# Layer 1 attention in eight units of two query tiles and one block, with the division in the turning

## The diff under test

The four groups become eight units u. A unit is one block (u % 2) of two query tiles, so four heads' rows: the two heads of each tile, in different halves of the rows. Scores alternate between the halves, and each half has its own bank; the stationary read is 128 queries wide, of which 65 are used, so the query buffer gets 64 columns of padding that GpSimd sets to zero. Turning is a matmul of the unnormalised exponentials with `rden`, a diagonal of reciprocals made by VectorE, which takes the place of the multiply over all probabilities. The weighted sums of the two heads of a tile go to different halves of the output partitions. `st` has four buffers, one for each of four units. On TensorE the order is scores u + 2, turning u, weighted sum u - 1. Half of the k of output tiles 0 and 1 is multiplied ahead of the turning of unit 7, and of tile 2 ahead of its weighted sum; the output projection has eight banks, and its wait for `y_out` goes. The masked bias is one operation in each of eight tiles. Scores 0 and 1 follow projection tiles 4 and 5.

```diff
-        st = view("soft", ha_at, 13520, 2 * 2 * GQ * KB).rearrange("p (q c) -> p q c", q=2)
+        st = view("soft", ha_at, 13520, 4 * GQ * KB).rearrange("p (q c) -> p q c", q=4)
...
-        qT = view("q_own", s_at, 7184, KT * OWN).rearrange("p (k c) -> p k c", k=KT)
-        vtok = view("v_tokens", s_at, 8224, 2 * 512).rearrange("p (j b c) -> p j b c", j=2, b=2)
-        pT = view("probs_turned", s_at, 9248, 2 * 4 * W).rearrange("p (q j b c) -> p q j b c", q=2, j=2, b=2)
+        q_wide = view("q_own", s_at, 7184, KT * OWN + 64)
+        qT = q_wide[:, 0:KT * OWN].rearrange("p (k c) -> p k c", k=KT)
+        vtok = view("v_tokens", s_at, 8288, 2 * 512).rearrange("p (j b c) -> p j b c", j=2, b=2)
+        pT = view("probs_turned", s_at, 9312, 2 * 2 * W).rearrange("p (q j c) -> p q j c", q=2, j=2)
+        rden = view("root_den", s_at, 10352, 2 * W).rearrange("p (q c) -> p q c", q=2)
...
-        def two_banks(b, step):
-            return ps.rearrange("p (b x) -> p b x", x=512)[:, b:b + step + 1:step, 0:W]
-        def attended(rows, t, half):
-            return o1[rows, GQ * t:GQ * t + GQ, half, :].rearrange("p r (b c) -> p b r c", b=2)
+        def attended(u, part):
+            at = GQ * (u // 4) + 2 * (u // 2 % 2)
+            return o1[:, at:at + 2, part, QB * (u % 2):QB * (u % 2) + QB]
+        def weighted_bank(u):
+            return bank(2 + u % 2)[:, 0:OWN].rearrange("p (r c) -> p r c", r=2)
+        def unit_heads(x, u):
+            at = 2 * GQ * (u // 4)
+            return x[:, at:at + 2 * GQ].rearrange("p (n h) -> p n h", n=2)[:, :, 2 * (u // 2 % 2):2 * (u // 2 % 2) + 2]
+        def unit_rows(x, u):
+            at = 2 * GQ * (u // 4)
+            return x[:, at:at + 2 * GQ].rearrange("p (n h) c -> p n h c", n=2)[:, :, 2 * (u // 2 % 2):2 * (u // 2 % 2) + 2]
...
-        def score_at(g):
-            return 4 if g == 0 else 0
+        def score_at(u):
+            return 4 + 2 * (u % 2)
...
+        WO_BANK = [4, 5, 6, 7, 0, 1, 2, 3]
...
-            def scores(g):
-                t, rows = g // 2, slice(HD * (g % 2), HD * (g % 2) + HD)
-                if g == 0:
-                    pe.wait_ge(q1_out, GQ)
+            def scores(u):
+                t, b = u // 4, u % 2
+                first = GQ * t + 2 * (u // 2 % 2)
+                pe.wait_ge(q1_out, min(KT, first + 2 + b))
+                if u == 0:
                     pe.wait_ge(v_tok, 2)
-                elif g == 1:
-                    pe.wait_ge(q1_out, KT)
-                else:
-                    pe.wait_ge(sc_out, g)
-                for r in range(GQ):
-                    for b in range(2):
-                        last = pe.matmul(bank(score_at(g) + r)[0:QB, KB * b:KB * b + KB], qT[rows, GQ * t + r, QB * b:QB * b + QB],
+                    pe.wait_ge(pad_set, 1)
+                if u > 1:
+                    pe.wait_ge(sc_out, u - 1)
+                for r in range(2):
+                    for n in range(2):
+                        rows = slice(HD * n, HD * n + HD)
+                        at = OWN * (first + r) + QB * b
+                        last = pe.matmul(bank(score_at(u) + n)[:, KB * r:KB * r + KB], q_wide[rows, at:at + P],
                                          KTt[rows, t, K_AT[b]:K_AT[b] + KB], start=True, stop=True)
                 last.then_inc(sc_done, 1)
...
-                if i == 5:
-                    scores(0)
+                if i in (4, 5):
+                    scores(i - 4)
...
-            def probs_turned(g):
-                pe.wait_ge(sc_prob, g + 1)
-                if g > 0:
-                    pe.wait_ge(pv_lo, g)
-                for b in range(2):
-                    for j in range(2):
-                        wide = P if j == 0 else KB - P
-                        for r in range(GQ):
-                            at = KB * (2 * r + b) + P * j
-                            last = pe.transpose(bank(4 + 2 * b + j)[0:wide, QB * r:QB * r + QB],
-                                                st[0:QB, g % 2, at:at + wide], ident[0:QB, 0:QB])
+            def probs_turned(u):
+                pe.wait_ge(sc_prob, u + 1)
+                if u == 0:
+                    pe.wait_ge(q1_out, 6)
+                else:
+                    pe.wait_ge(pt_out, 2 * u)
+                for j in range(2):
+                    wide = P if j == 0 else KB - P
+                    for r in range(GQ):
+                        at = KB * r + P * j
+                        last = pe.matmul(bank(j)[0:wide, QB * r:QB * r + QB], st[0:QB, u % 4, at:at + wide],
+                                         rden[0:QB, u % 2, QB * r:QB * r + QB], start=True, stop=True)
                 last.then_inc(pt_done, 1)
-            def weighted(g):
-                t, half = g // 2, g % 2
-                pe.wait_ge(pt_out, 2 * g + 2)
-                for b in range(2):
-                    for j in range(2):
-                        rows = P if j == 0 else KB - P
-                        last = pe.matmul(bank(4 + b)[HD * half:HD * half + HD, 0:W],
-                                         vtok[0:rows, j, b, P * t + HD * half:P * t + HD * half + HD],
-                                         pT[0:rows, g % 2, j, b, :], start=(j == 0), stop=(j == 1))
+            def weighted(u):
+                t, b = u // 4, u % 2
+                pe.wait_ge(pt_out, 2 * u + 2)
+                if u < 2:
+                    pe.wait_ge(q1_out, 7 + u)
+                else:
+                    pe.wait_ge(pv_lo, u - 1)
+                for j in range(2):
+                    rows = P if j == 0 else KB - P
+                    for n in range(2):
+                        last = pe.matmul(bank(2 + u % 2)[HD * n:HD * n + HD, 0:OWN],
+                                         vtok[0:rows, j, b, P * t + HD * n:P * t + HD * n + HD],
+                                         pT[0:rows, u % 2, j, OWN * n:OWN * n + OWN], start=(j == 0), stop=(j == 1))
                 last.then_inc(pv_done, 1)
-            scores(1)
-            scores(2)
-            for g in range(KVH):
-                probs_turned(g)
-                weighted(g)
-                if g == 0:
-                    scores(3)
+            def out_product(d, k):
+                wh, wl = wo_split[d]
+                return two(bank(WO_BANK[d])[:, 0:2 * OWN], wh[:, k, :], wl[:, k, :],
+                           o1[:, k].rearrange("p i c -> p (i c)"), k == 0, k == KT - 1)
+            wo_split = {}
+            for u in range(2 * KVH):
+                if u + 2 < 2 * KVH:
+                    scores(u + 2)
+                probs_turned(u)
+                if u > 0:
+                    weighted(u - 1)
+                if u == 6:
+                    pe.wait_ge(pv_lo, 4)
+                    pe.wait_ge(sc_out, 7)
+                    for d in range(2):
+                        wo_split[d] = w_ready(N_WO + d)
+                        for k in range(GQ):
+                            out_product(d, k)
+            wo_split[2] = w_ready(N_WO + 2)
+            pe.wait_ge(sc_out, 8)
+            for k in range(GQ):
+                out_product(2, k)
+            weighted(2 * KVH - 1)
 
             for d in range(KT):
-                wh, wl = w_ready(N_WO + d)
+                if d > 2:
+                    wo_split[d] = w_ready(N_WO + d)
                 if d == 0:
-                    pe.wait_ge(pv_lo, KVH)
-                    pe.wait_ge(sc_out, KVH)
-                if d >= 4:
-                    pe.wait_ge(y_out, KT * 2 + d - 3)
-                for k in range(KT):
+                    pe.wait_ge(pv_lo, 2 * KVH)
+                for k in range(GQ if d < 3 else 0, KT):
                     if d == KT - 1 and k == 5:
                         folded_sums(2)
-                    last = two(bank(d % 4)[:, 0:2 * OWN], wh[:, k, :], wl[:, k, :],
-                               o1[:, k].rearrange("p i c -> p (i c)"), k == 0, k == KT - 1)
+                    last = out_product(d, k)
...
-            def exponentials(g):
-                act.wait_ge(sc_max, g + 1)
-                for i in range(2 * GQ):
-                    e = st[0:QB, g % 2, KB * i:KB * i + KB]
-                    act.activation(e, e, ACT.Exp, bias=stat[0:QB, g % 2, 1, i:i + 1],
-                                   accum_out=stat[0:QB, g % 2, 2, i:i + 1])
-                act.activation(stat[0:QB, g % 2, 3, :], stat[0:QB, g % 2, 3, :], ACT.Exp).then_inc(sc_exp, 1)
-            def probs_out(g):
-                act.wait_ge(pt_done, g + 1)
+            def exponentials(u):
+                act.wait_ge(sc_max, u + 1)
+                for r in range(GQ):
+                    e = st[0:QB, u % 4, KB * r:KB * r + KB]
+                    act.activation(e, e, ACT.Exp, bias=stat[0:QB, u % 4, 1, r:r + 1],
+                                   accum_out=stat[0:QB, u % 4, 2, r:r + 1])
+                act.activation(stat[0:QB, u % 4, 3, :], stat[0:QB, u % 4, 3, :], ACT.Exp).then_inc(sc_exp, 1)
+            def probs_out(u):
```

(123 more changed lines are left out.)

5 lines of the change are left out of this document (3 added, 2 removed).

## The computation

```python
s = jnp.einsum('bnqhgd,bnkhd->bnhgqk', q, k_band) * (SWA_HEAD_DIM ** -0.5)
s = jnp.where(mask, s + bias, -jnp.inf)
m = jnp.maximum(jnp.max(s, axis=-1, keepdims=True), sink)
e = jnp.exp(s - m)
p = e / (jnp.sum(e, axis=-1, keepdims=True) + jnp.exp(sink - m))
o = jnp.einsum('bnhgqk,bnkhd->bnqhgd', p, v_band)
return o.reshape(B, S, SWA_HEADS * SWA_HEAD_DIM) @ w_o
```

## The kernel as it stood

| | us |
|---|---|
| median of 3 runs (lowest, highest) | 982.99 (981.42, 984.85) |
| profiled execution | 979.81 |
| span of its slowest core, core 5 | 977.8 |
| TensorE busy | 882.6 (90%) |
| VectorE busy | 721.6 (74%) |
| ScalarE busy | 460.1 (47%) |
| GpSimd busy | 131.8 (13%) |

### Its profile

One profiled execution on the slowest core, in us unless ns is written; L12 is line 12 of the kernel. 1 busy time (PEld: TensorE's weight loads), 2 busy tenths in 40 slices (PEclk: granted clock), 3 DMA queues, 4 the chain that ended last, 5 costly groups with the idle time before them and its releaser, 6 DMA issues.

```text
span 977.8 us, 16306 instructions; the slowest of 8 cores (964.4 to 977.8 us)
## 1 busy us (share of the span) xinstructions
PE 882.6 (90%) x6406; PEld 814.7 (83%) x6406; DVE 721.6 (74%) x1169; ACT 460.1 (47%) x848; POOL 131.8 (13%) x130
## 2 busy tenths in 40 slices
PE   3399989999999899998989999999987878999896
PEld 2278978888899898988979999999876447999896
DVE  2874556888668867877678888897488528899864
ACT  2363442222312132343556666645375436998762
POOL 0000000000000000000044444300120001355400
PEclk9699999999999999999989999999798558999999
DMA  8997463443288859777717767699234005688770
GB/s 242 339 295 178 139 205 108 156 144 111 90 257 275 280 204 289 233 227 231 258 50 236 238 230 236 218 303 322 87 109 150 22 1 173 189 265 259 241 250 27
DMA packets 58773, 192.35 MB, mean 197 GB/s; under 512 B 6086, under 2 KB 13640, under 8 KB 58441
## 3 DMA queue, kind: packets, MB, share of 16 engines
q1 hardware_dynamic: 49712, 177.67, 55.9%
q10 hardware_dynamic: 8985, 13.64, 5.1%
HBM read 187.56 MB, written 3.73 MB: 196 GB/s over the span
## 4 chain that ended last, share of the span: by engine, by line
PE 51%; DVE 26%; DMA 9%; issue 6%; ACT 5%; POOL 1%; SPq 1%; ACTq 0%; DVEq 0%; POOLq 0%
PE ps L446 13%; PE ps L448 13%; PE ps L447 13%; DVE w_split L1317 10%; DMA raw<-in_stream 6%; ACT w_split L938 3%; DVE raw L1300 3%; PE ps L452 2%; PE ps L453 2%; PE ps L895 2%; DMA raw_first<-in_stream 2%; PE ps L838 1%; DVE raw_first L1300 1%; DVE conv L1743 1%; PE ps L706 1%
## 5 line engine op out<-in xcount | busy, mean ns | idle before, releaser
L1317 DVE TENSOR_TENSOR w_split<-raw,w_split 128x1024 fp32r<-128x1024 f32 x224 | 275.3, 1233 | 85.3 <-ACT w_split L938 81.5
L938 ACT ACTIVATE w_split<-raw 128x1024 fp32r<-128x1024 f32 x224 | 234.4, 1052 | 137.0 <-DMA raw<-in_stream 86.3
L446 PE MATMUL ps<-tokens,w_split 128*128 128x260 f32 (+1 forms) x448 | 146.3, 327 | 18.5 <-DVE tokens L1375 11.7
L448 PE MATMUL ps<-tokens,w_split 128*128 128x260 f32 (+1 forms) x448 | 143.2, 320 | 0.0
L447 PE MATMUL ps<-tokens,w_split 128*128 128x260 f32 (+1 forms) x448 | 142.6, 318 | 0.0
L1300 DVE SCALAR_TENSOR_TENSOR raw<-raw,c_row 128x1024 f32<-128x1024 f32 x96 | 119.2, 1252 | 19.8 <-DMA raw<-in_stream 19.5
L446 PE MATMUL ps<-h_layer,w_split 128*128 128x260 f32 x384 | 110.2, 287 | 5.8 <-POOL h_layer L1900 5.8
L446 PEld LDWEIGHTS ps<-tokens,w_split 128*128 128x128 f32 x448 | 86.5, 193 | 28.6 <-issue 10.5
L447 PE MATMUL ps<-h_layer,w_split 128*128 128x260 f32 x384 | 109.3, 285 | 0.0
L448 PE MATMUL ps<-h_layer,w_split 128*128 128x260 f32 x384 | 109.2, 284 | 0.0
L1863 POOL TENSOR_TENSOR small<-small 65x4 f32<-65x4 f32 (+2 forms) x13 | 13.0, 1001 | 698.9 <-DVE small L1339 347.0
(11 more groups left out here) (219 smaller groups left out, 2025.7 us busy)
## 6 DMA issues: line engine op xcount, KB each, us to landing
raw<-in_stream SPq DMA_DIRECT2D x312, 512.0 KB, 4.9
raw_first<-in_stream SPq DMA_DIRECT2D x16, 512.0 KB, 17.6
raw<-in_xt SPq DMA_DIRECT2D x8, 512.0 KB, 5.3
x_keys<-in_x ACTq DMA_DIRECT2D x2, 1528.0 KB, 15.3
gs_dram<-spare ACTq DMA_DIRECT2D x16, 130.0 KB, 3.6
silu_g<-gs_dram ACTq DMA_DIRECT2D x1, 2080.0 KB, 8.9
x_keys<-in_x SPq DMA_DIRECT2D x1, 1040.0 KB, 15.4
qtab<-in_qtab ACTq DMA_DIRECT2D x1, 1040.0 KB, 8.9
```

The source lines that it names most:

```text
L446: pe.matmul(o, wh, xh, start=first, stop=False)
L448: return pe.matmul(o, wl, xh, start=False, stop=last)
L938: act.activation(w_r[:, m % NW, 0, :], landed(act, PLACE[m]), ACT.Copy).then_inc(w_hi, 1)
L1317: v.tensor_tensor(w_r[:, m % NW, 1, :], landed(v, PLACE[m]), w_r[:, m % NW, 0, :].bitcast(F32), ALU.subtract).then_inc(raw_used, 1)
```

## Measured

Run time went down by 0.79%.

The changed kernel takes 975.61 us (median of 4 runs, 975.28 to 975.90) against 982.20 for the kernel before (4 runs, 980.99 to 984.85). The ratio is 0.9921, 95% interval 0.9892 to 0.9950: 6.6 us saved, where 8.4 were forecast.

A forecast was written before the change was run, and what follows sets the result against it. It took TensorE at half clock, with hand-offs in between, as the bound. An output projection 5.6 us earlier plus 2.8 at its tile 3 made 8.4, so 983.0 - 8.4 = 974.6 us, range 963 to 983.

The forecast's parts named there:

- The start: Layer 1 attention up to the loop: first turning at 751.6 us, clock falling there, second turning at 755.9.
- Scores and weighted sum: Per unit, with paired heads overlapping: scores 1.7 us at half clock, 0.9 at full; weighted sum 1.4 and 0.85.
- Turning: Per unit on TensorE: 16 records at 0.12 us make 2.0 us at half clock; 1.2 taken at full.
- Changes of shape: Draining of TensorE when the tiling mode changes, with three shapes a unit: charged at nothing.
- The round: One unit of the loop, taken as a dependence: 2.0 + 1.4 + 1.8 = 5.2 us at half clock, 3.85 at full.
- the way back: In the loop, high half, low half, next reciprocals and hand-offs after the weighted sum: 1.8 us.
- The clock: Half through the loop, full again by about 789 us; a rival had it back within the loop, chance 0.33.
- The output projection: Projection proper goes on at 793.8 us against 799.43, 5.6 earlier; 2.8 if the clock does not rise.
- The split of tile 3: Weight split in the output projection, 2.4 us after its start where it was 5.2: 2.8 more saved.
- Sum: Whole saving: 5.6 + 2.8 = 8.4 us, or 4.7 with the clock staying down; forecast's chance 0.42.

The follow-up runs named there:

- e3_transposed: Changed kernel with the division back on VectorE and turning by eight one-record transposes; 969.0 us, ratio 0.9858.
- e2_unpaired: Changed kernel with both matmuls of one head before those of the other, in scores and weighted sum; 987.1 us, ratio 1.0053.
- e10_three_loads: Changed kernel with each head's 192 columns turned in three pieces of 64 in place of 128 and 64; 970.4 us, ratio 0.9881.
- e8_transposed_late_lo: e3_transposed with the low half of unit u-2 computed behind the division of unit u; 965.8 us, ratio 0.9820.
- e4_hold_start: Changed kernel with 13 dense matmuls, results unread, put where TensorE idled ahead of the first turning; 976.2 us, ratio 0.9938.
- e5_hold_units: e4_hold_start plus four or two such filler matmuls behind the scores of units 3 to 7; 967.5 us, ratio 0.9826.
- e7_no_early: Changed kernel with the first halves of output tiles 0 to 2 back behind the last unit; 978.4 us, ratio 0.9968.
- e9_all: e8_transposed_late_lo with filler matmuls ahead of the first turning and four, then three, a unit in the loop; 963.8 us, ratio 0.9814.

## Review

### Why the prediction was right, and where it was not

- **The start: right.** First turning 24.0 us into the stretch predicted (751.6 - 727.58), 23.3 measured (752.90 - 729.62); the clock fell in the gap ahead of it.
- **Scores and weighted sum: right.** 1.7 and 0.9 predicted for the scores, 1.65 and 0.92 measured; 1.4 and 0.85 for the weighted sum, 1.33 (e3_transposed) and 0.81. That heads in different halves overlap was an assumption, called one, and it held. It does not hang on their alternation: scores overlapped without it (e2_unpaired), and so did the pieces of e10_three_loads. In the weighted sum the order changes the sequence of shapes too, and that is the likelier cause of its 2.51.
- **Turning: the step that failed.** "16 x 0.12 = 2.0 at half" took the pace of transposes for matmuls of the same shape. Measured: 2.92, and 1.55 at full for 1.2. What I had named as a way to be wrong, that the 128-wide loads are not hidden, is what happened. A 128-wide fp32 load goes every 0.213 us, the 64-wide records every 0.107, and e10_three_loads and e3_transposed each remove the cost in another way. The Trainium skill (TensorE: Matmul & The Clock Gate, LDWEIGHTS) says that a load takes time by its columns and not its rows; its formula gives an estimate of 107 ns for 128. The trace agrees that fewer columns take less time, and no run here varies the rows alone; at 1.2 GHz it shows twice that figure for these fp32 matmuls.
- **Changes of shape: put at nothing, and they are not.** "I charge nothing for it" rested on the scores of 766.39, which began 0.08 us before the weighted sum had ended. The loads of the kernel before say more:

```profile
765.34 0.28 PEld L895 LDWEIGHTS ps<-probs_turned,v_tokens 64*64 64x64 f32 x2 [0.77 <-issue]
766.39 4.77 PEld L838 LDWEIGHTS ps<-k_window,q_own 64*65 64x65 f32 x16 [0.77 <-issue]
```

  At each change of shape the load engine stood idle until the last matmul was nearly out. The 0.1 us a record that the prediction put down to an unhidden 64-wide load is at least in part this. After the change the same pauses are 0.34 to 0.44. The price was inside the measured pieces from which the terms for scores and weighted sum were taken, which may be why these came out even so.
- **The round: 5.2 predicted, 5.60 measured, and of another kind.** I took it as a dependence, turning to weighted sum to VectorE and back, with the scores lying under it. Turning and weighted sum stand in that dependence and in TensorE's own sum alike, so the longer turning did not swap the two. What decides is the way back, 1.8 predicted, against the scores, 1.7 predicted: it measured 1.44 (the idle time before 785.37) against 1.58, so TensorE's own sum is the round by 0.14, and VectorE waits 2.01 in each. The near number is partly luck: the turning was 0.85 longer than predicted, and the weighted sum (0.2) and the way back (0.2, as the scores took its place) gave about half of that back. With transposes the dependence is indeed what shows (e3_transposed, idle 0.39), and moving the low half removes it (e8_transposed_late_lo).
- **The clock: right in kind.** Half through the loop, back during the early output products, some 63 us into the stretch for 61.4 ("by 789"). e4_hold_start shows that the units lose it even when they start with it, and e5_hold_units that two dense matmuls a round keep it. Whether that is because the fillers are dense or because they fill idle time, no run separates.
- **The output projection.** "5.6 us" earlier was 3.8. From the second turning to the seventh the loop took 27.9 for 26.0; the rest to the projection 12.3 for 11.9; the start up to the second turning gave back 0.5. The split of tile 3: 2.4 behind predicted, 2.6 measured. Of the early halves' share e7_no_early measures 1.6 in all.
- **Sum.** 3.8 + 2.6 = 6.4 on the two cores compared, 6.6 in the medians, for 8.4. The difference of 2.0 is mainly the loop's 1.9, and the loop's is the turning less what the other terms gave back. The saving was forecast with a turning too cheap and a way back too dear; the forecast of the time held because its range was wide enough for both.

### What to carry to other kernels

Price a matmul whose moving operand is narrower than its stationary one by its loads, and never by the row of a transpose of the same shape; folding a scale into a transpose doubles its records and, here, cost 1.8 us a unit against half a microsecond on VectorE. Once a loop is a cycle through several engines, work out both the cycle and each engine's own sum, and strike out what stands in both: the larger of what is left decides the round, and a small error in one term can swap them. Look at the load engine's idle time where the shape of the stationary operand changes, and consider keeping matmuls of one shape together, which no run here has priced. Where TensorE is at half clock, a few dense matmuls in the loop can pay (e5_hold_units, stretch 73.5), but removing the costly work did as much without them (e8_transposed_late_lo, 73.6), and both together little more (e9_all, 72.7).

### What the runs showed of the hardware

- fp32 matmuls of 65 moving columns start every 0.213 us with 128 stationary columns and every 0.107 with 64, at 1.2 GHz: with 128 the load sets the pace. Sixteen records, half of each kind, took 2.92 at half clock and 1.55 at full (fifteen of them in the rows). Eight transposes of the same shapes took 1.13 and 0.69.
- Where the shape of the stationary operand changes from 64 by 64 to 64 by 128, or from 128 by 64 to 64 by 64, the loads pause for 0.34 us at 1.2 GHz; from the scores to the turning for 0.44.
- Matmuls whose results fill different column halves run beside each other (24 records in 2.01 us), also in blocks of eight, where all have one shape. Eight records of the weighted sum took 1.33; where another shape stood between the two heads' matmuls, 2.51, and no overlap shows.
- Two row halves overlap whether they alternate or not (1.65 and 1.66 for eight records, 2.7 in one half).
- TensorE busy for 15 of 15 us with the units alone stayed at 1.2 GHz; with two dense 128x128 matmuls of 256 columns a round, and busy for 19.40 of 20 us, it stayed at 2.4.
